# One layer of a hybrid state-space, attention and mixture-of-experts model: work reordered in the state-space stage, at the turn to the routed experts, and in the final additions

### What is the reference?

```python
def _block(x, c, past, ...):
    sh1, sc1, gt1, sh2, sc2, gt2 = _adaln(c, w_ada, b_ada, 6)
    h = _norm_modulate(x, g_norm1, sh1, sc1)
    mix, state = _hybrid_mixer(h, past, ...)      # S5 scan + attention
    x = x + (gt1[:, None, :] * mix.astype(jnp.float32)).astype(x.dtype)
    h = _norm_modulate(x, g_norm2, sh2, sc2)
    ff = _moe_ffn(h, w_router, router_bias, w_eg, w_eu, w_ed, w_sg, w_su, w_sd)
    x = x + (gt2[:, None, :] * ff.astype(jnp.float32)).astype(x.dtype)
    return x, state

def _moe_ffn(h, ...):
...
    _, idx = lax.top_k(jnp.where(expert_mask, biased, -jnp.inf), TOP_K)
    w = jnp.take_along_axis(scores, idx, axis=1)
    w = w / jnp.sum(w, axis=-1, keepdims=True) * ROUTED_SCALE
    routed = _grouped_experts(x2, idx, w, w_eg, w_eu, w_ed)
    shared = _swiglu(x2, w_sg, w_su, w_sd)
    return (routed + shared).reshape(Bn, L, Dm)

y_prompt = _norm_modulate(xp, g_final, shp, scp)   # after the last block
```

### Which lines change?

In the S5 stage the S products stand ahead of the K products; half of the U evictions and all K evictions move from VectorE to ScalarE, and the skip product and addition to GpSimd, in other buffers. The copies into M and the last move of Y are split between SyncE's queue and ScalarE's. In the shared stage the products of the routing tables stand one or two tiles further ahead, the index products of rounds 0 and 1 stand before the last tile's down product, the first two gathers before the last tile's product on GpSimd, and the weights of two experts are issued before the store of tile 5. At the end x1 and the second half are loaded while the last rounds run; GpSimd's queue adds the first half by accumulating transfers, three in flight; VectorE scales, and TensorE adds x1 in PSUM by products with the identity; ScalarE squares, and VectorE normalizes, straight from PSUM. Renamed semaphores and buffer declarations are left out here.

```diff
-        y_rows = arena(4352, NT, D)
-        y_rows2 = [arena(13568 + D * t, D) if t < 5 else arena(27680 + D * (t - 5), D) for t in range(NT)]
+        fin_s_cols = xb[:, 0:3 * KD * NS].rearrange("p (q k n) -> p q k n", q=3, k=KD)
+        fin_rows = arena(21504, 6, D)
+        y_rows = [arena(13568 + D * t, D) for t in range(7)] + [arena(27648, D), arena(28672, D)]
...
         N_PACK = 45
+        FIRST_LOADS = 5
...
+        def move_y(eng, q, groups):
+            eng.wait_ge(y_stored[q % 2], 16 * (q // 2 + 1))
+            for g in groups:
+                dst = yT[g * GI:(g + 1) * GI, q, :].rearrange("i (s c) -> i s c", s=CH)
+                eng.dma_start(dst, yg_dram[8 * q + g].rearrange("(s i) c -> i s c", s=CH)).then_inc(y_moved, 16)
...
+            pe.wait_ge(moved, 16 * CH)
+            fill(pe, "UTS", 2)
+            for g in range(G):
+                ins = pe.transpose(slot[2][:, g * NSEQ:(g + 1) * NSEQ], u8[:, g].rearrange("p t i -> p (t i)"), ident[0:NSEQ, 0:NSEQ])
+            full(ins, "UTS")
+            slots.wait_empty(pe, "UTS")
+            slots.wait_empty(pe, ("UT", 7))
+            slots.wait_empty(pe, ("UT", 6))
+            for gp in range(GP):
+                b = (0, 1, 3)[gp % 3]
+                fill(pe, ("S", gp), b)
+                for g2 in range(2):
+                    for ri in range(2):
+                        ins = pe.matmul(slot[b][NST * g2:NST * (g2 + 1), ri * 136:(ri + 1) * 136], BS[:, gp, g2, ri, :], U[:, 2 * gp + g2, :], start=True, stop=True)
+                full(ins, ("S", gp))
...
-            pe.wait_ge(moved, 16 * CH)
-            fill(pe, "UTS", 2)
-            for g in range(G):
-                ins = pe.transpose(slot[2][:, g * NSEQ:(g + 1) * NSEQ], u8[:, g].rearrange("p t i -> p (t i)"), ident[0:NSEQ, 0:NSEQ])
-            full(ins, "UTS")
-            slots.wait_empty(pe, "UTS")
-            slots.wait_empty(pe, ("UT", 7))
-            slots.wait_empty(pe, ("UT", 6))
-            for gp in range(GP):
-                b = (0, 1, 3)[gp % 3]
-                fill(pe, ("S", gp), b)
-                for g2 in range(2):
-                    for ri in range(2):
-                        ins = pe.matmul(slot[b][NST * g2:NST * (g2 + 1), ri * 136:(ri + 1) * 136], BS[:, gp, g2, ri, :], U[:, 2 * gp + g2, :], start=True, stop=True)
-                full(ins, ("S", gp))
...
             for q in range(4):
-                pe.wait_ge(state_ready, q + 1)
+                pe.wait_ge(dve_pieces, q + 1)
...
                 shared_down(t - 1)
-                if t == 4:
+                if t == 2:
...
                     full(ins, "CN")
-                if t == 5:
+                if t == 4:
...
                     full(ins, "PM")
-                if t == 7:
+                if t == 6:
...
-            slots.wait_empty(pe, "BT")
-            slots.wait_empty(pe, "PM")
-            index(0, 0)
-            index(1, 1)
+                if t == 7:
+                    slots.wait_empty(pe, "BT")
+                    slots.wait_empty(pe, "PM")
+                    index(0, 0)
+                    index(1, 1)
...
-            for t in range(1, NT):
+            for t in range(NT):
                 m = rows(t)
-                pe.wait_ge(ld_y[t], 48)
+                pe.wait_ge(dve_pieces, 4 + t + 1)
...
                     cols = slice(n * 512, (n + 1) * 512)
-                    pe.matmul(slot[t % 2][0:m, cols], ident[0:m, 0:m], y_rows[0:m, t, cols], start=True, stop=False)
-                    ins = pe.matmul(slot[t % 2][0:m, cols], ident[0:m, 0:m], y_rows2[t][0:m, cols], start=False, stop=True)
+                    pe.matmul(slot[t % 2][0:m, cols], ident[0:m, 0:m], x1[0:m, t, cols], start=True, stop=False)
+                    ins = pe.matmul(slot[t % 2][0:m, cols], ident[0:m, 0:m], y_rows[t][0:m, cols], start=False, stop=True)
...
             full(dve, ("ADA", NADG - 1))
-            for q in range(8):
+            for q in range(0, 8, 2):
...
                 empty(cp(dst, slot[2 + q % 2].rearrange("p (g r a n) -> p g r a n", g=2, r=2, a=2)), ("BS", q))
-            for q in range(8):
-                full(dve, ("K", q))
-                empty(cp(Ksb[:, groups_of(q)[0]:8 * (q // 2 + 1):2, :], slot[4 + q % 2][0:GI, :].rearrange("p (g n) -> p g n", g=4)), ("K", q))
-            slots.wait_empty(dve, ("K", 7))
-            slots.wait_empty(dve, ("K", 6))
-            skip = arena(13056, G * GI, parts=GI).rearrange("p (g i) -> p g i", g=G)
-            dlink(tt(skip, ident[0:GI, 0:GI].unsqueeze(1).to_broadcast([GI, G, GI]), d_t.unsqueeze(2).to_broadcast([GI, G, GI]), ALU.mult))
-            dlink(tt(Ksb[:, :, 0:GI], Ksb[:, :, 0:GI], skip, ALU.add))
-            dve.sem_inc(k_ready, 1)
...
                     m, s_ = rows(t), int(t == 8)
-                    dve.wait_ge(ld_y[t], 48)
+                    dve.wait_ge(ld_y[t], 32)
+                    dve.wait_ge(y_added[t % 3], 16 * (t // 3 + 1))
                     if t == 0:
-                        dlink(tt(y_rows[0:m, t, :], y_rows[0:m, t, :], y_rows2[t][0:m, :], ALU.add))
                         dve.wait_ge(rows_ready, 1)
-                        dlink(tt(y_rows[0:m, t, :], y_rows[0:m, t, :], fin_rows[0:m, s_, :], ALU.mult))
-                    else:
-                        full(dve, ("YA", t))
-                        empty(tt(y_rows[0:m, t, :], slot[t % 2][0:m, :], fin_rows[0:m, s_, :], ALU.mult), ("YA", t))
-                        slots.wait_empty(dve, ("YA", t))
-                    tt(x1[0:m, t, :], x1[0:m, t, :], y_rows[0:m, t, :], ALU.add).then_inc(x2_ready, 1)
-                if 1 <= t <= NT:
-                    m = rows(t - 1)
-                    dve.wait_ge(x2_sq, t)
-                    ts(ssq[0:m, t - 1:t], ssq[0:m, t - 1:t], 1.0 / D, EPS, ALU.mult, ALU.add).then_inc(x_var, 1)
+                    tt(y_rows[t][0:m, :], y_rows[t][0:m, :], fin_rows[0:m, s_, :], ALU.mult).then_inc(dve_pieces, 1)
...
                     dlink(dve.reciprocal(rstd[0:m, i:i + 1], rstd[0:m, i:i + 1]))
-                    dlink(stt(x1[0:m, i, :], x1[0:m, i, :], rstd[0:m, i:i + 1], fin_rows[0:m, 2 + s_, :], ALU.mult, ALU.mult))
+                    empty(stt(x1[0:m, i, :], slot[i % 2][0:m, :], rstd[0:m, i:i + 1], fin_rows[0:m, 2 + s_, :], ALU.mult, ALU.mult), ("YA", i))
+                    slots.wait_empty(dve, ("YA", i))
                     tt(x1[0:m, i, :], x1[0:m, i, :], fin_rows[0:m, 4 + s_, :], ALU.add).then_inc(y_out_ready, 1)
+                if 1 <= t <= NT:
+                    m = rows(t - 1)
+                    dve.wait_ge(x2_sq, t)
+                    ts(ssq[0:m, t - 1:t], ssq[0:m, t - 1:t], 1.0 / D, EPS, ALU.mult, ALU.add).then_inc(x_var, 1)
...
             mod_out(3)
+            for q in range(1, 8, 2):
+                full(act, ("UT", q))
+                empty(f(U[:, 4 * q:4 * q + 4, NSEQ:], slot[4 + q % 2].rearrange("p (g c) -> p g c", g=4), ACT.Copy), ("UT", q))
...
                 full(act, ("S", gp))
-                if gp == 14:
-                    act.wait_ge(toeplitz, 16 * CH)
...
                 empty(f(S[:, :, gp, :], slot[b][:, 0:272].rearrange("p (r c) -> p r c", r=2), ACT.Copy), ("S", gp))
+            for q in range(8):
+                full(act, ("K", q))
+                empty(f(Ksb[:, groups_of(q)[0]:8 * (q // 2 + 1):2, :], slot[4 + q % 2][0:GI, :].rearrange("p (g n) -> p g n", g=4), ACT.Copy), ("K", q))
+            act.wait_ge(k_ready, 1)
+            act.wait_ge(zeroed, 1)
+            for c in range(1, CH, 2):
+                act.dma_start(M[c * GI:(c + 1) * GI, :, c * GI:P], Ksb[:, :, 0:(CH - c) * GI]).then_inc(toeplitz, 16)
...
                 if q == 3 and j == 0:
-                    act.wait_ge(y_stored, 16)
+                    act.wait_ge(y_stored[0], 16)
...
+            move_y(act, 3, range(4, 8))
...
             for t in range(NT + 1):
-                if t < NT:
-                    m = rows(t)
-                    act.wait_ge(x2_ready, t + 1)
-                    if t:
-                        act.wait_ge(x2_sq, t)
-                    f(sq_junk2[0:m, :], x1[0:m, t, :], ACT.Square, accum_out=ssq[0:m, t:t + 1]).then_inc(x2_sq, 1)
...
                     f(rstd[0:m, t - 1:t], ssq[0:m, t - 1:t], ACT.Sqrt).then_inc(x_std, 1)
+                if t < NT:
+                    m = rows(t)
+                    full(act, ("YA", t))
+                    if t:
+                        act.wait_ge(x2_sq, t)
+                    f(sq_junk2[0:m, :], slot[t % 2][0:m, :], ACT.Square, accum_out=ssq[0:m, t:t + 1]).then_inc(x2_sq, 1)
...
-            pool.wait_ge(y_stored, 64)
+            slots.wait_full(pool, ("K", 7))
+            plink(pool.tensor_tensor(skip, ident[0:GI, 0:GI].unsqueeze(1).to_broadcast([GI, G, GI]), d_t.unsqueeze(2).to_broadcast([GI, G, GI]), ALU.mult))
+            slots.wait_empty(pool, ("K", 7))
+            slots.wait_empty(pool, ("K", 6))
+            pool.tensor_tensor(Ksb[:, :, 0:GI], Ksb[:, :, 0:GI], skip, ALU.add).then_inc(k_ready, 1)
```

(144 more changed lines are left out.)

### What does the profiler show before the change?

One profiled execution on the slowest core, in us unless ns is written; L12 is line 12 of the kernel. 1 busy time (PEld: TensorE's weight loads), 2 busy tenths in 40 slices (PEclk: granted clock), 3 DMA queues, 4 the chain that ended last, 5 costly groups with the idle time before them and its releaser, 6 DMA issues.

```text
span 1866.1 us, 25278 instructions
## 1 busy us (share of the span) xinstructions
PE 1686.1 (90%) x8888; PEld 901.4 (48%) x8888; DVE 806.5 (43%) x2396; ACT 438.0 (23%) x881; POOL 236.8 (13%) x191
## 2 busy tenths in 40 slices
PE   3798779999929989999897999999999999999984
PEld 1456556664516655566543444444444444444441
DVE  3994910014315542264543443434334444443338
ACT  0322222101416643322211111111111111111122
POOL 0000010000101103100001112222222221122210
PEclk8899778999969989999898999999999999999988
DMA  7961350001120046510634999999999999999566
GB/s 266 377 235 32 73 182 1 1 0 68 54 69 24 24 157 208 192 45 35 209 102 180 401 356 377 376 377 377 378 377 377 380 355 348 369 377 377 143 209 242
DMA packets 108857, 407.19 MB, mean 218 GB/s; under 512 B 26679, under 2 KB 37595, under 8 KB 79020
## 3 DMA queue, kind: packets, MB, share of 16 engines
q1 hardware_dynamic: 89724, 336.36, 46.9%
q0 software_dynamic: 19008, 69.21, 14.0%
HBM read 340.30 MB, written 63.78 MB: 217 GB/s over the span
## 4 chain that ended last, share of the span: by engine, by line
PE 71%; DVE 11%; issue 8%; DMA 4%; SPq 3%; ACT 2%; POOL 0%; DVEq 0%; POOLq 0%; ACTq 0%
PE psum L1101 25%; PE psum L1112 12%; PE psum L735 6%; PE psum L941 4%; PE psum L1080 3%; PE psum L770 3%; PE psum L750 2%; PE psum L783 2%; PE psum L722 2%; DMA arena<-in_w_ada 2%; PE psum L848 2%; PE psum L802 1%; PE psum L1119 1%; PE psum L969 1%; DVE arena L1338 1%
## 5 line engine op out<-in xcount | busy, mean ns | idle before, releaser
L1101 PE MATMUL psum<-arena 128*32 128x512 f32 (+2 forms) x2016 | 464.5, 597 | 1.1 <-ACT arena L2189 1.1
L1101 PEld LDWEIGHTS psum<-arena 128*32 128x32 f32 (+2 forms) x2016 | 169.3, 139 | 242.2 <-issue 240.3
L1112 PE MATMUL psum<-arena,tail 128*32 128x512 f32 (+2 forms) x1000 | 231.6, 595 | 0.0
L1802 DVE TENSOR_TENSOR arena<-arena,psum 128x256 f32<-128x256 f32 x65 | 39.6, 609 | 339.2 <-ACT arena L2194 336.2
L2346 POOL DMA_INDIRECT moe_rows<-arena x64 | 101.3, 1584 | 576.0 <-DVE arena L1830 419.9
L1112 PEld LDWEIGHTS psum<-arena,tail 128*32 128x32 f32 (+2 forms) x1000 | 79.9, 138 | 105.3 <-issue 105.3
L2194 ACT ACTIVATE arena<-psum 128x256 f32<-128x256 f32 x65 | 24.9, 383 | 445.1 <-PE psum L1101 445.1
L735 PE MATMUL psum<-arena 128*128 128x384 f32 (+1 forms) x384 | 118.9, 473 | 0.0
L770 PE MATMUL psum<-arena 128*128 128x512 f32 (+2 forms) x192 | 76.5, 509 | 35.8 <-DVEq L1507 35.4
L735 PEld LDWEIGHTS psum<-arena 128*128 128x128 f32 x384 | 73.7, 192 | 44.7 <-issue 1.5
L941 PE MATMUL psum<-arena 128*128 128x512 f32 x192 | 86.0, 601 | 1.1 <-DVE arena L1602 0.5
(11 more groups left out here) (525 smaller groups left out, 2181.7 us busy)
## 6 DMA issues: line engine op xcount, KB each, us to landing
arena<-in_w_exp_gate SPq DMA_DIRECT2D x66, 1024.0 KB, 19.4
arena<-in_w_exp_up SPq DMA_DIRECT2D x66, 1024.0 KB, 24.2
arena<-in_w_exp_down SPq DMA_DIRECT2D x66, 1024.0 KB, 20.9
arena<-in_w_ada SPq DMA_DIRECT2D x12, 2048.0 KB, 9.9
arena<-in_w_ada_final SPq DMA_DIRECT2D x4, 2048.0 KB, 8.0
arena<-in_cache_k SPq DMA_DIRECT2D x32, 256.0 KB, 4.0
arena<-in_cache_v SPq DMA_DIRECT2D x32, 256.0 KB, 3.6
arena<-moe_rows SPq DMA_DIRECT2D x16, 512.0 KB, 11.1
```

The lines of the kernel that those rows point to most:

```text
L1101: ins = pe.matmul(slot[2 + par][lo:hi, :].rearrange("p (u n) -> p u n", u=2), xTs[:, par, k, lo:hi], gu, start=(k == 0), stop=(k == KD - 1))
L1112: ins = pe.matmul(slot[1][lo:hi, n * 512:(n + 1) * 512], hTs[:, k, lo:hi], down_ring[at][:, k * D + n * 512:k * D + (n + 1) * 512], start= ...
```

### How long did it take before?

| | |
|---|---|
| time, median of 3 (us) | 1873.58 (1873.1 to 1874.11) |
| profiled execution: its own time, its span (us) | 1867.87, 1866.1 |
| TensorE, VectorE, ScalarE, GpSimd busy (share of the span) | 90%, 43%, 23%, 13% |
| TensorE's idle time before the first transposes of gathered rows (us) | 6.7 |
| TensorE's granted clock, 1012 to 1019 and 1019 to 1032 us | 0.50, 0.64 |
| last scatter of a round, issue to landing (us) | 6.0 |
| load of one tile from the routed sums at the end, issue to landing (us) | 11.1 |

### What was predicted before the run?

TensorE is busy for 90% of the span, but where the change acts something else ends last; everything between is bound by TensorE or a queue starting with it. Gains 12 + 9 + 12 = 33 give 1841 us, range 1832 to 1854.

### What happened to the run time?

Run time went down by 0.78%.

The changed kernel takes 1857.47 us (median of four, 1856.81 to 1858.72) beside 1873.34 us for the kernel before; the ratio is 0.9922 with a 95% interval of 0.9907 to 0.9938. That is 15.9 us less, where 33 were forecast; the time lies outside the stated range of 1832 to 1854.

The account below looks back on a forecast made before the run.

Parts of the forecast that it names:

- 12 + 9 + 12 = 33 us: Whole kernel: gains of 12 us in the state-space stage, 9 at the turn to routed work, 12 at the end.
- splitting the last move over two queues gives about 1 more: State-space stage, last move of Y: two queues instead of one gain about 1 us, making 12 for the stage.
- the 11 us of the earlier recurrence: State-space stage: VectorE's recurrence needs only the S products, now ahead, so it starts about 11 us earlier.
- put by the forecast near 207: State-space stage: K copies, skip addition and Toeplitz copies end later, near 207, but before VectorE's fourth piece.
- of the clock loss 4 should go: Turn to routed work: 4 us of the first gate-up's loss (10.18 us instead of 6.97, granted clock 0.5 to 0.64) should go.
- of the forecast 5.5: Turn to routed work: 5.5 us of TensorE's 6.7 us idle time before the gathered rows land should go.
- the 0.5 us for work no longer hidden: Turn to routed work: index products no longer hidden cost 0.5 us, leaving a gain of 9.
- loads issued early and a lighter queue bring the first tile 2 to 4 us forward: Final stage: early loads and a lighter queue bring the first tile 2 to 4 us forward, within the stage's 12.
- 9 had been put down for seven: Final stage: 1.23 us off each of the seven tiles at which all of it repeats, 9 us.
- The row of 1.23 us that the forecast read as the addition: Final stage: of VectorE's 5.1 us a tile, an addition of 1.23 us goes to TensorE.
- The rival: Final stage: nine accumulating transfers run one after another at 11.1 us, end 46 us later, 1898 us; slower given 0.03.
- the 6 that had been assumed: Final stage: accumulating transfers, three in flight at some 6 us each like the last scatter, should keep ahead.

### Why was the prediction wrong?

**The direction and the three places were right, the sum was not.** It forecast 12 + 9 + 12 = 33 us, and the kernel gained 15.9 us. Each of the three parts applied alone to the kernel before gained about half of its share or less: 6.5, 3.2 and 5.6 us, which add up to the whole within the intervals. The wait that was aimed at did shrink in each place. In the state-space stage part of the gain went again in the last moves of Y; at the turn the low clock, for which 4 us had been put down, stayed, because shorter pauses ahead of the routed rounds are enough for it; and in the final stage the first tile came no earlier, because a slower transfer and a moved product now stand ahead of it.

**State-space stage, 12 forecast, 6.5 measured; the step "splitting the last move over two queues gives about 1 more" failed, and not all of the 11 us of the earlier recurrence arrived.** The recurrence did start earlier, by 9.5 us in the trace and 11.3 against the start of a stage that itself began 1.8 us later. Its fourth and last piece came 9.5 us earlier against that start, since one scan took 4.45 us instead of 2.63 beside the skip product and addition that had been moved to GpSimd. This longer scan is not on the chain of the change, though. The copies of K into M, put by the forecast near 207, landed only at 212 (the eight took 14 us over two queues as over one), so that TensorE was still 4.0 us behind with the earlier quarters of the Y products when the last piece came. It then ran the last quarter at a granted clock of 1.00 in 5.3 us, where the kernel before took 9.7 at 0.50. So the last Y product came 9.8 us earlier against the start of the stage. The late copies cost nothing in sum: with the copies left out the last Y product came 61.3 us after the first S product, beside 59.9 to 62.0 in four profiles with them.

From that product to the gated unit the forecast saw 1 us less, and it became 2.4 more: 12.3 us instead of 9.9 (12.0 to 12.3 in four profiles of the changed stage, 9.9 to 10.0 in three of the old one). The change moves each quarter of Y only when the next has been stored, so that the third quarter's eight moves stand behind the last store together with the last eight. The last of them is issued as early as before, 6.5 us behind that store, but lands 4.9 us later instead of 2.5, while the DMA engines' share is 1.04 instead of 0.48. With the copies left out and each quarter moved at once on one queue, as in the kernel before, the move lands in 2.4 us and the distance is 9.9 again; with the copies alone left out they are 5.6 and 13.0. That it is the deferred moves and not the second queue is read from the landing times; no run changed one of them alone. With the copies in place, moving at once took 17.3 us, since the quarters then come faster than SyncE can store and move them. In the traces 9.8 less 2.4 are the 7.4 us by which the stage is shorter.

The Trainium skill, page "SBUF — State Buffer", section "Who interferes with whom", says that a VectorE instruction with two SBUF inputs contends with a GpSimd instruction that reads SBUF. The scan of 4.45 us agrees: in the trace only the one beside GpSimd's two instructions (1.27 and 1.25 us) is long, and the other three take 2.63.

**Turn to the routed rounds, 9 forecast, 3.2 measured; the term "of the clock loss 4 should go" failed.** The forecast took the 6.7 us wait for the gathered rows for the reason of the low clock. That wait did shrink, by 4.4 us of the forecast 5.5; but the first gate-up took 9.97 us after 10.18, and with the last tile's down product (3.12 us after 3.68) only 0.8 us of the clock loss came back. Shorter pauses are enough for a low clock. It falls before the gathers matter, behind TensorE's pause for the last shared tile (1.95 us before, 2.87 after), in both kernels: here the windows of the kernel before (stretch, its length, TensorE busy, granted clock, DMA share, GB/s):

```profile
1005.00:1007.00 2.00, 0.46 (x13) 1.00 0.11 47
1007.00:1008.60 1.60, 0.48 (x3) 0.74 0.82 294
1008.60:1010.00 1.40, 1.40 (x4) 0.50 0.84 252
```

and of the kernel after:

```profile
1004.80:1007.60 2.80, 0.00 (x0) 1.00 0.41 170
1007.60:1008.30 0.70, 0.34 (x2) 1.00 0.49 193
1008.30:1010.00 1.70, 1.67 (x6) 0.69 0.00 0
1010.00:1011.50 1.50, 1.45 (x4) 0.50 0.00 0
```

The pause of 2.35 us that is left of the long one can be enough too. With this part of the change alone the clock was at 1.00 again during that pause, so that the transposes behind it took 1.06 us; then it fell once more and the first gate-up took 9.92. The windows of that run:

```profile
1017.30:1019.60 2.30, 0.02 (x2) 1.00 0.00 0
1019.60:1020.70 1.10, 1.03 (x13) 0.98 0.95 205
1020.70:1021.80 1.10, 0.25 (x10) 0.50 0.84 160
1021.80:1023.80 2.00, 1.96 (x3) 0.50 0.98 401
```

With TensorE kept busy by unread products in both pauses the clock stayed at 1.00 and the first gate-up took 7.13 us, with the DMA engines just as full; the filling took as much time as the clock gave, so that the kernel was no faster (1856.58 us). Filling one pause alone was not tried. The second miss of this part is the 0.5 us for work no longer hidden: it was 2.6. The index products ahead of the last tile take 1.1 us with their wait; the block table's transposes, one tile further ahead, now need the PSUM buffer of the down product made just before, and wait 1.2 us for ScalarE to empty it; 0.3 us is the clock of the first shared tile.

**Final stage, 12 forecast, 5.6 measured; "loads issued early and a lighter queue bring the first tile 2 to 4 us forward" failed.** The spacing was right: 3.86 us a tile after 5.11, which made 7.5 us over six spacings where 9 had been put down for seven. (The row of 1.23 us that the forecast read as the addition is the scaling, which stays on VectorE; the addition takes as long, so the term holds.) The first normalized tile came 26.8 us after the last scatter's issue, 26.4 before (26.7 to 27.4 in five profiles of the changed stage, 25.9 to 28.8 in three of the old one), so it came no earlier. Its first half cannot be read before the last scatter lands, however early the other loads are issued. From that landing the chain before ran 8.8 us to the data of the second tile, 8.9 through TensorE's products of two tiles and 2.7 through VectorE. After the change it runs 10.2 us to the data of the first tile, 9.48 of them an accumulating transfer on GpSimd's queue, then 1.4 of VectorE's scaling, 5.6 of TensorE's products of one tile at a granted clock of 0.50 at their start, and 3.0 of ScalarE and VectorE. What was saved on TensorE went to the transfer and to steps that are now one behind the other. Holding back the accumulating transfers of tiles 1 and 2 until that of tile 0 had landed changed neither (8.95 us, and the first tile after 26.65). The last two tiles then lost 1.5 us more, most of it the last: only two PSUM buffers turn, so its products start when tile 6 has been read. The chain of the change goes through that wait:

```profile
1842.27 1.29 DVE arena L1864
1843.56 0.14 issue
1843.70 1.04 PE psum L1174 x2
...
1849.10 1.29 DVE arena L1864
```

In sum: -7.5 + 1.5 + 0.4, which is to rounding the 5.7 us by which this stage is shorter in the traces.

**The rival** of the prediction, accumulating transfers one after another at 11.1 us, did not come: with three in flight they took 6.8 to 13.1 us each (median 7.9) instead of the 6 that had been assumed, but were issued some 2.5 us apart and kept ahead of VectorE's 3.86.

### What carries over to other kernels?

When work leaves the chain, price what arrives there in its place: the moved product, the new kind of transfer, the transfers that now share the last stretch. Deferring transfers puts more of them behind the last piece of work; whether that is better depends on how close together the pieces come. And before the clock that TensorE loses is put down to its longest wait, look in the windows for where it fell: a shorter pause ahead of that wait may have done it already, and what is left of the long one may do it again, and then shortening it gives back the wait but not the clock.

### What was not expected of the hardware?

Accumulating transfers into SBUF filled the DMA engines at half the rate of plain loads: a share of 1.06 with 210 GB/s from 1812 to 1825 in the kernel after, where plain loads in the same stretch of the kernel before had 419 GB/s at 1.02.

```profile
1812.00:1825.00 13.00, 11.86 (x25) 4.69 (x24) 8.06 (x11) 4.60 (x8) 4.27 (x5) 0.90 1.06 210
```

```profile
1812.00:1825.00 13.00, 12.35 (x25) 5.43 (x26) 6.89 (x9) 4.68 (x7) 0.00 (x0) 0.87 1.02 419
```

The first is the window of the kernel after, the second of the kernel before; the columns are the busy times of TensorE, its weight loads, VectorE, ScalarE and GpSimd, and then granted clock, DMA share and GB/s.

Eight copies of 1.2 MB in all within SBUF, nearly all in packets under 512 bytes, took as long over two issuing queues as over one: 14.2 us from 182.5 to 196.7 in the kernel before, 14.1 from 198.1 to 212.2 after.
